# Hyena filter taps, norm and spectrum computed among the first modulation products, kept in DRAM, with the tap transform split by token parity

**Trace summary.** One profiled execution on the slowest core, in us unless ns is written; L12 is line 12 of the kernel. 1 busy time (PEld: TensorE's weight loads), 2 busy tenths in 40 slices (PEclk: granted clock), 3 DMA queues, 4 the chain that ended last, 5 costly groups with the idle time before them and its releaser, 6 DMA issues.

```text
span 2293.0 us, 18565 instructions
## 1 busy us (share of the span) xinstructions
PE 2156.4 (94%) x8158; PEld 1035.7 (45%) x8158; DVE 790.6 (34%) x1081; ACT 127.5 (6%) x266; POOL 67.0 (3%) x105
## 2 busy tenths in 40 slices
PE   5998899999999999999999899999999999988886
PEld 1454555555555555555444553333333333322222
DVE  2111476456547677520022611222111211121114
ACT  0012200000000000000000100000000000000000
POOL 1000000000000001000100000000000000000001
PEclk8999999999999999999999899999999999999998
DMA  9951165521246677673699589999999999999993
GB/s 385 400 218 55 37 225 194 179 68 55 74 134 229 225 256 258 242 235 110 237 389 331 199 345 427 428 428 427 428 428 428 427 428 428 428 427 428 428 427 156
DMA packets 156528, 667.79 MB, mean 291 GB/s; under 512 B 7711, under 2 KB 83571, under 8 KB 121248
## 3 DMA queue, kind: packets, MB, share of 16 engines
q1 hardware_dynamic: 150800, 644.37, 70.8%
q0 software_dynamic: 5232, 19.09, 2.2%
q10 hardware_dynamic: 416, 3.15, 0.4%
HBM read 663.20 MB, written 3.38 MB: 291 GB/s over the span
## 4 chain that ended last, share of the span: by engine, by line
PE 67%; DMA 27%; DVE 2%; SPq 2%; issue 0%; ACT 0%; DVEq 0%; ACTq 0%
PE ps L767 14%; DMA ring<-in_w_up_dram 13%; DMA ring<-in_w_gate_dram 13%; PE ps L976 9%; PE ps L1121 7%; PE ps L782 7%; PE ps L797 7%; PE ps L670 4%; PE ps L1011 3%; PE ps L547 2%; DMA ring<-in_w_ada_dram 1%; PE ps L1097 1%; PE ps L559 1%; PE ps L917 1%; SPq L338 1%; PE ps L724 1%
## 5 line engine op out<-in xcount | busy, mean ns | idle before, releaser
L976 PE MATMUL ps<-ring,arena 128*64 128x512 f32 (+1 forms) x2048 | 468.7, 601 | 34.4 <-DMA ring<-in_w_gate_dram 24.5
L767 PE MATMUL ps<-arena,ring 128*128 128x384 f32 x1024 | 331.9, 486 | 0.0
L1357 DVE SCALAR_TENSOR_TENSOR arena<-ring,arena 128x2048 f32<-128x2048 f32 x120 | 282.2, 2352 | 54.0 <-DMA ring<-in_w_ada_dram 49.2
L976 PEld LDWEIGHTS ps<-ring,arena 128*64 128x64 f32 (+1 forms) x2048 | 140.6, 137 | 351.9 <-issue 257.3
L767 PEld LDWEIGHTS ps<-arena,ring 128*128 128x128 f32 x1024 | 194.3, 190 | 137.5 <-issue 2.6
L1806 DVE TENSOR_TENSOR arena<-ps,arena 128x512 f32<-128x512 f32 x180 | 116.0, 686 | 387.7 <-PE ps L917 387.7
L1011 PE MATMUL ps<-ring,arena 128*64 128x512 f32 x1024 | 227.8, 599 | 11.8 <-DMA ring<-in_w_down_dram 9.2
L797 PE MATMUL ps<-ring,arena 128*128 128x512 f32 x384 | 168.5, 598 | 3.1 <-DVE arena L1621 3.1
L782 PE MATMUL ps<-arena,ring 128*128 128x384 f32 x512 | 166.4, 486 | 0.0
L1121 PE MATMUL ps<-arena,ring 128*128 128x384 f32 x512 | 165.6, 486 | 0.0
L1011 PEld LDWEIGHTS ps<-ring,arena 128*64 128x64 f32 x1024 | 71.6, 137 | 155.2 <-issue 132.2
(11 more groups left out here) (296 smaller groups left out, 1353.4 us busy)
## 6 DMA issues: line engine op xcount, KB each, us to landing
ring<-in_w_gate_dram SPq DMA_DIRECT2D x64, 2048.0 KB, 23.6
ring<-in_w_up_dram SPq DMA_DIRECT2D x64, 2048.0 KB, 24.5
ring<-in_w_down_dram SPq DMA_DIRECT2D x64, 2048.0 KB, 25.6
ring<-in_w_ada_dram SPq DMA_DIRECT2D x32, 2048.0 KB, 14.5
ring<-in_w_in_dram SPq DMA_DIRECT2D x29, 2048.0 KB, 8.6
ring<-in_w_out_dram SPq DMA_DIRECT2D x24, 2048.0 KB, 12.7
ring<-in_w_ada_dram SPq DMA_DIRECT2D x32, 1024.0 KB, 18.8
ring<-in_w_o_mla_dram SPq DMA_DIRECT2D x8, 1024.0 KB, 11.2
```

The costliest lines, as they stand in the source:

```text
L767: mm = pe.matmul(ps[j][:, 0:NT], w[:, k, j * P:(j + 1) * P], hT[:, k, :], start=(k == 0), stop=(k == KD - 1))
L976: mm = pe.matmul(ps[j // 4][64 * half:64 * half + m, :], xe_w[g % 2][:, c0:c0 + m], w[:, k4, half * 512:(half + 1) * 512], start=(k == 0), ...
L1357: ins = dve.scalar_tensor_tensor(sums[:, c, :], w[:, j, :], col, sums[:, c, :], ALU.mult, ALU.add)
```

**Timings so far.**

| | before |
|---|---|
| time, median of 3 (range) | 2293.68 us (2293.22 to 2295.65) |
| profiled execution: its time / its span | 2294.76 us / 2293.0 us |
| TensorE busy | 2156.4 us (94%) |
| VectorE busy / ScalarE busy | 790.6 us (34%) / 127.5 us (6%) |
| read from HBM / written | 663.20 MB / 3.38 MB |
| chain that ended last | PE 67%, DMA 27%, DVE 2% |

**Reference program.**

```python
def implicit_filter(L, p):
    ...
    hdn = jnp.sin(freq1 * (feats @ w1 + b1))
    hdn = jnp.sin(freq2 * (hdn @ w2 + b2))
    h = hdn @ f32(p['hy_filt_w3']) + f32(p['hy_filt_b3'])       # taps, (L, 2*1024)
    window = jnp.exp(-t[:, None] * deltas)
    h_fwd = h[:, :HY_WIDTH] * window
    h_bwd = h[:, HY_WIDTH:] * window
    kernel = jnp.concatenate([h_fwd, zeros, h_bwd[:0:-1]], axis=0)
    return kernel / (jnp.sum(jnp.abs(kernel), axis=0, keepdims=True) + EPS)

def fft_long_conv(z, kernel):
    zf = jnp.fft.rfft(z, n=2 * L, axis=1)
    kf = jnp.fft.rfft(kernel, n=2 * L, axis=0)
    return jnp.fft.irfft(zf * kf[None], n=2 * L, axis=1)[:, :L]

def hyena_branch(u_proj, p):                                    # once for each token group
    x0, x1, v = jnp.split(short_conv3(u_proj, ...), 3, axis=-1)
    z = x1 * v
    y = fft_long_conv(z, implicit_filter(L, p)) + z * p['hy_skip']
    return x0 * y
```

**Patch.** The taps, norms and spectra of both halves are made at the front of the kernel: `filter_taps(0)` after `ada(2)`, `filter_spectrum(1)` before `ada(7)`. Their inputs (third filter layer, window, transform tables) are loaded at the start on ScalarE's queue, after the tokens. The latent taps are made for even and odd tokens apart, so that a transform of each parity to 128 frequencies, a sum and a difference give all 256; ScalarE takes absolute values and copies. The eight spectra are stored to DRAM after the q weights are requested, and `hyena()` loads them back. The first q and kv weights, which share memory with the filter's buffers, are requested once both halves' spectra are done, before slab 12 in place of slab 8. In `hyena()` the latents' and context's token spectra are made together, half of the inverse table and a mirrored forward table are made by ScalarE, and two x0 blocks use another bank. The core of the diff:

```diff
-        window = view(A_MG + 4608, 3, 512)
+        sp_c = view(A_MG + 4608, 2, 512)
+        f_mir = view(A_MG + 5632, 2, 2, P)
...
-        kA = view(Y, 2, 512)
-        kB = view(Y + 1024, 2, 512)
+        prod = view(Y, 3, 512)
+        kA = view(A_ACC, 3, 512)
+        kB = view(A_ACC + 1536, 3, 512)
+        w3 = view(A_MG, 2, HY, parts=HID + 1)
+        window = view(A_MG + 2048, 3, HY)
+        f_even = view(A_MG + 5120, 2, 2, P)
+        f_ctx = view(A_MG + 5632, 2, LC)
+        spec_l = [view(Y + 2048, 2, 2, 512), view(A_ACC + 4096, 2, 2, 512)]
+        spec_c = [view(Y + 4096, 2, 512), view(A_MG + 5120, 2, 512)]
         spP = view(Y, 2, 512)
         spQ = view(Y + 1024, 2, 512)
         kSr = view(Y + 2048, 2, 512)
         kSs = view(Y + 3072, 2, 512)
+        kSc = view(Y + 6656, 2, 512)
...
-                    if (a, b) == (1, 0):
-                        sp.wait_ge(S["xT_ps"], KD)
+                    if (a, b) == (1, 4):
+                        sp.wait_ge(S["spec_done"], 2)
+                        sp.wait_ge(S["ctx_done"], 2)
                         sp.dma_start(q_half, w_in_v[:, 0:8, 0:QL]).then_inc(ld_wq, 16)
...
                     sp.dma_start(kv_half[1], w_in_v[:, 8:KD, COL_KV:COL_HY]).then_inc(ld_wkv2, 16)
-                    dst, src = slot(n, 8, QL), w_in_v[:, 8:KD, 0:QL]
+                    sp.dma_start(slot(n, 8, QL), w_in_v[:, 8:KD, 0:QL]).then_inc(full[n % RING], 16)
+                    for c in range(2):
+                        lat = spec_dram[c, :, 0:2048].rearrange("p (a b n) -> p a b n", a=2, b=2)
+                        sp.dma_start(lat, spec_l[c]).then_inc(st_spec, 16)
+                        sp.dma_start(spec_dram[c, :, 2048:3072].rearrange("p (a n) -> p a n", a=2), spec_c[c])\
+                            .then_inc(st_spec, 16)
+                    continue
...
-            pool.dma_start(dft, consts["dft"]).then_inc(ld_dft, 16)
-
-            def load_w3(c, s):
-                w = t["hy_filt_w3"][0].rearrange("h (d n) -> h d n", d=2)
...
+            pool.dma_start(f256, tab_f).then_inc(ld_dft, 16)
+            pool.dma_start(f128, consts["dft"][:, 1024:1280].rearrange("p (c k) -> p c k", c=2)).then_inc(ld_dft, 16)
+            pool.dma_start(i256[:, :, 0, :], tab_i[:, :, 0, :]).then_inc(ld_dft, 16)
+            pool.dma_start(i128, consts["dft"][:, 2304:2560].rearrange("p (c n) -> p c n", c=2)).then_inc(ld_dft, 16)
+            def load_spec_lat(c, s):
+                lat = spec_dram[c, :, 0:2048].rearrange("p (a b n) -> p a b n", a=2, b=2)
+                pool.dma_start(kSr, lat[:, 0]).then_inc(s, 16)
+                pool.dma_start(kSs, lat[:, 1]).then_inc(s, 16)
+            def load_spec_ctx(c, s):
+                pool.dma_start(kSc, spec_dram[c, :, 2048:3072].rearrange("p (a n) -> p a n", a=2)).then_inc(s, 16)
+            pool.wait_ge(st_spec, 64)
+            load_spec_ctx(0, ld_sc)
...
             store_stage(0, 3, 64)
+            load_spec_lat(0, ld_sl)
             load_bada(3)
-            pool.wait_ge(S["kab_done"], 3)
-            load_w3(1, ld_w3b)
-            pool.dma_start(window, consts["window"][:, :, 512:1024]).then_inc(ld_w3b, 16)
+            pool.wait_ge(S["pq_done"], 2)
+            load_spec_lat(1, ld_sl)
+            pool.wait_ge(S["pq_done"], 3)
+            load_spec_ctx(1, ld_sc)
...
                 pe.wait_ge(S["av_done"], H)
                 x0_more(KD)
                 pe.wait_ge(S["hy_done"], 8)
-                pe.wait_ge(ld_dft, 16)
                 pe.wait_ge(S["ada_rows"], 3)
-                pe.wait_ge(S["ones_done"], 1)
-                kp = 0
                 for c in range(2):
+                    first = 4 * c
                     if c:
                         pe.wait_ge(S["pq_done"], 3)
                     for b in range(4):
                         for tile in range(3):
-                            mm = pe.transpose(ps[tile][:, b * P:(b + 1) * P],
+                            mm = pe.transpose(ps[first + tile][:, b * P:(b + 1) * P],
                                               zT[:, 4 * c + b, tile * P:(tile + 1) * P], ident)
                     mm.then_inc(S["zt_ps"], 1)
-                    pe.wait_ge((ld_w3, ld_w3b)[c], 48)
+                    x0_more(8 + 8 * c)
+                    pe.wait_ge(S["zt_done"], 3 * (c + 1))
+                    pe.wait_ge(ld_dft, 64)
+                    pe.wait_ge(S["mir_done"], 1)
                     if c:
                         pe.wait_ge(S["y_done"], 4)
-                    for lat in (1, 0):
-                        nf = 2 if lat else 1
-
-                        for i, pb in enumerate((1, 2) if lat else (0,)):
...
+                    for fb in range(2):
+                        for cs in range(2):
+                            for pb in range(2):
+                                mm = pe.matmul(ps[2 * fb + cs][:, :], (f256[:, cs, pb, 0:P], f_mir[:, cs, pb, :])[fb], z_tok[:, 1 + pb, :],
+                                               start=(pb == 0), stop=(pb == 1))
+                        mm.then_inc(S["zf_ps"], 1)
+                    for cs in range(2):
+                        mm = pe.matmul(ps[4 + cs][:, :], f128[:, cs, :], z_tok[:, 0, :], start=True, stop=True)
+                    mm.then_inc(S["zf_ps"], 1)
                     x0_more(8)
-                x0_more(KD)
+                    pe.wait_ge(S["pq_done"], 3 * c + 2)
+                    for b in range(4):
+                        for cs, src in enumerate((spP, spQ)):
+                            for fb in range(2):
+                                pe.matmul(ps[b][:, LC:NT], src[:, fb, b * P:(b + 1) * P], i256[:, cs, fb, :],
+                                          start=(cs == 0 and fb == 0), stop=(cs == 1 and fb == 1))
+                    pe.wait_ge(S["pq_done"], 3 * c + 3)
+                    for b in range(4):
+                        for cs in range(2):
+                            mm = pe.matmul(ps[b][:, 0:LC], sp_c[:, cs, b * P:(b + 1) * P], i128[:, cs, :],
+                                           start=(cs == 0), stop=(cs == 1))
+                        mm.then_inc(S["yT_ps"], 1)
+                x0_more(8 * KD - x0_at[0])
             def gates():
+                pe.wait_ge(S["y_done"], 8)
                 for b in range(8):
...
             pe.wait_ge(ld_const, 16)
             pe.wait_ge(S["silu_done"], 1)
             pe.transpose(ps[0][:, 0:32], c_rows, ident[0:32, 0:32]).then_inc(S["condT_ps"], 1)
-            pe.wait_ge(ld_vec, 64)
-            pe.transpose(ps[1][:, 0:108], vec_rows, ident[0:108, 0:108]).then_inc(S["vec_ps"], 1)
+            pe.wait_ge(ld_filt, 112)
+            pe.wait_ge(S["condT_done"], 1)
+            pe.matmul(ps[0][0:HID, 0:NT], fw1, feats, start=True, stop=True).then_inc(S["filt_ps"], 1)
             pe.wait_ge(ld_x, 32)
             for b in range(KD):
                 if b >= 4:
                     mm = pe.transpose(ps[2 + b % 4][:, tile * P:(tile + 1) * P],
                                       acc[:, tile, b * P:(b + 1) * P], ident)
                 mm.then_inc(S["xT_ps"], 1)
-            pe.wait_ge(ld_filt, 112)
-            pe.wait_ge(S["condT_done"], 1)
-            pe.matmul(ps[0][0:HID, 0:NT], fw1, feats, start=True, stop=True).then_inc(S["filt_ps"], 1)
-            for n in range(5):
+            pe.wait_ge(S["sin_done"], 1)
+            pe.matmul(ps[1][0:HID, 0:NT], fw2, fh1, start=True, stop=True).then_inc(S["filt_ps"], 1)
+            pe.wait_ge(ld_vec, 64)
+            pe.transpose(ps[0][:, 0:108], vec_rows, ident[0:108, 0:108]).then_inc(S["vec_ps"], 1)
+            for n in range(3):
                 ada(n)
-            pe.wait_ge(S["sin_done"], 1)
+            def filter_taps(c):
+                cs = slice(c * 512, (c + 1) * 512)
+                for blk, (b0, b1) in enumerate(((3, 4), (5, 6), (0, 1))):
+                    tok = slice(LC + blk, NT, 2) if blk < 2 else slice(0, LC)
+                    for d, bank in enumerate((b0, b1)):
+                        mm = pe.matmul(ps[bank][:, :], hdn[:, tok], w3[:, d, cs], start=True, stop=True)
+                    mm.then_inc(S["kp_ps"], 1)
+            def filter_norm(c, blk):
+                pe.wait_ge(S["mag_done"], 3 * c + blk + 1)
+                for b in range(4):
+                    mm = pe.matmul(ps[2][:, 4 * blk + b:4 * blk + b + 1], prod[:, blk, b * P:(b + 1) * P], ones,
+                                   start=True, stop=True)
+                mm.then_inc(S["kn_ps"], 1)
+            def filter_spectrum(c):
+                filter_norm(c, 0)
+                filter_norm(c, 1)
+                for cs, src in enumerate((kA, kB)):
+                    for odd in range(2):
+                        mm = pe.matmul(ps[3 + 2 * cs + odd][:, :], f_even[:, cs, odd, :], src[:, odd, :],
+                                       start=True, stop=True)
+                mm.then_inc(S["kf_ps"], 1)
+                filter_norm(c, 2)
+                for cs, src in enumerate((kA, kB)):
```

(185 more changed lines are left out.)

98 lines of the change are left out of this document (9 added, 89 removed).

**Forecast.** TensorE was taken to bound the convolution, and slab DMA, then the new filter chain, the front. Saving 36 us and starting the q projection 24 us later gave -12 us, 2282 us, 8 times in 10 between 2268 and 2296.

**Effect.** New time over old: 0.9981, so close to no change.

| | before | after |
|---|---|---|
| time, median of 20 | 2293.53 us | 2289.43 us |
| ratio of the times, 95% interval | | 0.9981, 0.9973 to 0.9988 |
| profiled execution: its time / its span | 2294.76 / 2293.0 us | 2287.64 / 2285.8 us |
| TensorE busy | 2156.4 us | 2144.6 us |
| q projection starts | 64.32 us | 95.60 us |

The kernel became 4 us faster, 0.19%, where 12 us (0.5%) were forecast: a third of the gain. One of the 20 executions of the kernel after took 3201.99 us at a mean granted clock of 0.651, and the ratio and its interval leave it out. The saving in the convolution is there in full, 37.4 us in the profile; the front takes 31.3 us of it back. From the start of the q projection to the convolution it takes 390 us, 2 us less than before.

What follows compares the result with a forecast made beforehand.

Steps and rivals of the forecast that it cites:

- 12 us (0.5%) were forecast: Whole kernel: -36 us in the convolution and +24 us at the front give -12 us, that is 2282 us.
- 24 us were forecast: Front of the kernel: the q projection was put at 88 us, 24 us later than before.
- the 88 us forecast: Start of the q projection: chain ends near 78 us, then q weights requested (5 us, behind slabs in flight), VectorE's modulation late.
- The convolution is bound by TensorE and loses 36 us.: Convolution, 456 to 614.5 us: TensorE busy 155.43 of 158.50 us; 35 us of matmuls and about 1 us of waits go.
- VectorE's products stay under the matmuls, stores and reloads of the spectra fall where DMA is idle.: Convolution: VectorE's 12.5 us per half stays under matmuls; storing and reloading 6 MB falls where DMA is mostly idle.
- The inputs, 2.5 MB, delay each weight slab by about 6 us.: Front, where the chain runs on the slabs' DMA at 398 GB/s: the filter's inputs delay each slab by about 6 us.
- The filter's chain is the larger price: two halves of 19 us each, from near 40 to 78 us.: Front: per half 13 us of VectorE operations plus about 6 us in series, started behind the third slab's product.
- Only then are the q weights requested, and 10 us later, at 88 us, the q projection starts.: End of the front: after both halves, 2.1 MB of q weights take 5 us behind slabs in flight; q projection at 88 us.
- -36 + 24: Sum for the whole kernel: convolution saving of 36 us against a q projection 24 us later, giving -12 us.
- The chain that was feared to end only near 115 us, with a loss: Strongest opposing case, front: slow loads and clock, q projection past 125 us, time about 2318 us; slower by over 0.2%: 0.11.

**Why the gain was a third of the forecast.**

The main cause: moving the filter to the front saved 35.9 us in the convolution and cost 31.6 us at the front, where 24 us were forecast. With the new convolution and the old front the kernel took 2257.82 us, the changed kernel 2289.43, the kernel before 2293.5. Two paths end at the q projection, the first product behind the modulation, and each ends later than the 88 us forecast: the filter's chain with the request of the q weights behind it (95.6 us, in the changed kernel), and the later place of that request in SyncE's queue (93.7 us, with nothing of the filter computed). The 31.6 us split, by kernels that add one part after the other, into 13.0 for loading the filter's inputs, 14.4 for requesting the q and kv weights behind four more weight slabs, and 4.2 for computing the filter and storing its spectra. The split hangs on this order: with the whole filter computed and the q weights brought ahead of those slabs, one place of the ring taken for them, the kernel took 2293.02 us, 22 us over the one that only loads the inputs. So 4.2 us is what the computing adds on top of the later request, and not its price by itself.

- *The convolution is bound by TensorE and loses 36 us.* Right: 35.9 us by time, 158.5 to 121.1 us in the profile, and TensorE busy 119.9 of 121.0 us there.
- *VectorE's products stay under the matmuls, stores and reloads of the spectra fall where DMA is idle.* Right for the products and the reloads as far as the trace shows: the convolution's chain has no wait for VectorE but the 1.5 us of the first x0 block, and none for a load. Wrong for the stores: they are requested at 128 to 133 us, and from 130 to 145 us the DMA engines are full (share 1.04, 399 GB/s). TensorE is busy 15.00 of 15.00 us there, so no price of it is seen.
- *The inputs, 2.5 MB, delay each weight slab by about 6 us.* Too small. With the inputs loaded and nothing computed from them, the eighth slab's product started at 66.9 us and not at 55.3, and the kernel was 13.0 us longer. I had divided bytes by the rate of the large slabs; between 12 and 35 us, while the inputs came in, the engines moved 299 GB/s and not 395.
- *The filter's chain is the larger price: two halves of 19 us each, from near 40 to 78 us.* This step failed. The chain ran from 43.5 to 85.6 us, and these 7.6 us are all that the q projection was later than forecast. It started late because the third slab's product, ahead of it, began at 40.26 us and took 3.23; the first half took 22.8 us and the second 19.4. In the first half, with the clock granted at 0.62 from 54.5 to 61.8 us, the eight matmuls of the latent transform took 5.44 us, in the second, at 1.00, 3.56; a weight slab's product of 1.83 us stands between the halves too.
- *Only then are the q weights requested, and 10 us later, at 88 us, the q projection starts.* The 10 us came out (85.6 to 95.6 us, the weights landing 9.6 us after their request), but that the chain alone sets the request was the second step that failed: the request's place in the queue is a path of its own, which the sum left out. With nothing of the filter computed and the request left behind four more slabs, 8.4 MB, the weights were requested at 71.6 us, landed at 93.5, and the projection started at 93.7. A chain that ended at 78 us would thus not have given 88. With nothing computed either, but the request ahead of those slabs, it came at 50.5 us, and the projection at 74.2. The Trainium skill, "DMA: Bandwidth & Descriptors", section "Queues, rings and completion order", says that on each DMA engine a queue's descriptors are consumed in ring order. The 21.8 us from request to landing agree: at 401 GB/s they are the weights' own 2.1 MB and a little over three slabs still ahead of them. That the chain was not the only path shows from the other side too: with half of it taken out the q projection moved by 1.7 us and the kernel by 3.5, with all of it taken out, but the weights requested in the same place, by 1.9 and 4.2.
- *Sum.* -36 + 24 should have read -36 + 32. The medians differ by 4.1 us, the two profiled executions by 7.1: 19 of the changed kernel's 20 executions spread from 2284.7 us at a mean granted clock of 0.986 to 2295.1 at 0.980. The chain that was feared to end only near 115 us, with a loss, did not come.

Neither path could be lifted alone: taking out half the chain gave 3.5 us, the q weights brought through the ring right behind the eighth weight slab gave nothing (2293.0 us; its profiled execution, with the chain and VectorE's modulation rows last, had TensorE at its lower clock), both together 12.2 us. That the q weights share memory with the filter's buffers, and so cannot keep their old place, is what ties the queue's price to the change; a layout in which they need not share was not tried.

**What to carry to other kernels.**

When work moves under a stretch that waits for DMA, price not only the work but every request that has to change its place in the queue: here a load issued four slabs later was requested and landed 21 us later, though all that it waited for was ready before. Price added loads by the rate that was measured while such loads run, and by what they take from the queue beside them. Before shortening a chain, look for a second path that ends at the same point; here the chain of waits of one profile showed one path, and only the kernels with the chain halved or left out showed the other.

**What the runs showed of the hardware.**

- 2.5 MB of inputs in rows of 0.5 to 8 KB lowered the rate of all 16 DMA engines together from 395 to 299 GB/s between 12 and 35 us, at the same busy share (1.03 and 1.04), in two kernels that differ by these loads and a wait for them.
- A 2.1 MB load on SyncE's queue, behind weight slabs that kept the DMA engines at about 400 GB/s, landed 21.8 us after its request in each of five kernels, whether it was requested at 38.4, 50.5 or 71.6 us; with the queue run down (166 GB/s from 85 to 87 us) it landed in 9.6 us.
- Two executions (the q weights early, with the whole chain and with half) in which TensorE was nearly without a pause (23.7 to 23.9 of 24.3 us busy, 40 to 64.3 us) had a granted clock of 0.50, the lower of the two levels, and the changed kernel's profiled one had 0.80 in the same stretch with 21.3 us busy. Ahead of it, from 25 to 40 us, TensorE had waited for slabs in all of them. The same 12 instructions that make the first half's taps took 10.5 us in both and 5.4 in the changed kernel. What decides it these runs do not show. In the one with the whole chain, the eighth slab's product, the last before the modulation, came 9 us later (93.5 and 84.4 us).
